# The causal mask of the diagonal score blocks: from a TensorE product into the scores' bank to a VectorE minimum over the exponentials

## The diff under test

The fifth matmul of the diagonal units is dropped. The table now holds 0 where a key lies behind its query and 3.0e38 elsewhere, and VectorE takes the minimum of the exponentials in PT and that table, in place, before the last product with V. A masked exponential becomes 0, every other one stays as it is. The planner gets the cost of the shorter score piece and a new VectorE piece (0.3 us, priority 0.1).

```diff
-        P.add("PE", ("S", n), 0.44 if is_diag(n) else 0.226, 1, [("qp", i)] +
+        P.add("PE", ("S", n), 0.226, 1, [("qp", i)] +
...
-        P.add("PE", ("PV", n), 0.228, 0, [("ex", n), ("vone", 0)] + vs +
+        if is_diag(n):
+            P.add("DVE", ("mk", n), 0.3, 0.1, [("ex", n)])
+        P.add("PE", ("PV", n), 0.228, 0, [("mk" if is_diag(n) else "ex", n), ("vone", 0)] + vs +
...
-        ident, negm = idb[:, 0:128], idb[:, 128:256]
+        ident, keep = idb[:, 0:128], idb[:, 128:256]
...
-                                       start=(x == 0 and m == 0), stop=(x == 1 and m == 1 and not is_diag(n)))
-                if is_diag(n):
-                    ins = e.matmul(B[:], lhsT=ident, rhs=negm.unsqueeze(1).to_broadcast([128, 4, 128]), start=False,
-                                   stop=True)
+                                       start=(x == 0 and m == 0), stop=(x == 1 and m == 1))
...
                 w.wait_ge(s_ex, n + 1)
+                if is_diag(n):
+                    w.wait_ge(s_mk, count["mk", n])
...
+            def mask(n):
+
+                Pt = PT[n % NPT]
+                w.wait_ge(d_const, 16)
+                w.wait_ge(s_ex, n + 1)
+                P3 = Pt[:].rearrange("p (a t) -> p a t", a=4)
+                e.tensor_tensor(out=P3, in0=P3, in1=keep.unsqueeze(1).to_broadcast([128, 4, 128]),
+                                op=ALU.min).then_inc(s_mk, 1)
...
+                elif kind == "mk":
+                    mask(*a)
...
-    tri = np.where(kk > qq, -30000.0, 0.0).astype(np.float32)
+    tri = np.where(kk > qq, 0.0, 3.0e38).astype(np.float32)
```

More of the change, by code:

```diff
@@ L565, in build_program @@
             "s_cdve"))
-        s_wcp, s_xcp, s_pw, s_ucb, s_W, s_bx, s_mx, s_pt, s_hm, s_mpw, s_tap, s_cpool, s_ones = (sem(n) for n in (
-            "s_wcp", "s_xcp", "s_pw", "s_ucb", "s_W", "s_bx", "s_mx", "s_pt", "s_hm", "s_mpw", "s_tap", "s_cpool", "s_ones"))
+        s_wcp, s_xcp, s_pw, s_ucb, s_W, s_bx, s_mx, s_pt, s_hm, s_mpw, s_tap, s_cpool, s_ones, s_mk = (sem(n) for n in (
+            "s_wcp", "s_xcp", "s_pw", "s_ucb", "s_W", "s_bx", "s_mx", "s_pt", "s_hm", "s_mpw", "s_tap", "s_cpool", "s_ones",
+            "s_mk"))
         def upto(keys):
```

## The computation

```python
P   = rmsnorm(x) @ W_in            # q | k | v | u | g
s   = einsum('bhiqd,bhikd->bhiqk', qblk, kt)      # i = 0, 1: the two maps
dist = qpos[:, None] - kpos[None, :]
s   = where(dist >= 0, s - slopes * dist, -inf)   # ALiBi and the causal mask
p   = softmax(s)
p   = p[:, :, 0] - lam * p[:, :, 1]
o   = einsum('bhqk,bhkd->bhqd', p, vt)
o   = rmsnorm(o) * (1 - lambda_init)
R   = rg_lru(conv4(u)) * gelu(g)
x   = x + concat(o, R) @ W_out
x   = x + square(relu(rmsnorm(x) @ W_up)) @ W_down
y   = rmsnorm(x)
```

## Baseline

| | |
|---|---|
| time, median | 1129.1 us |
| lowest run | 1128.66 us |
| profiled execution | 1126.27 us, span 1125.2 us |
| TensorE matmuls busy | 1077.7 us (96%) |
| VectorE busy | 598.4 us (53%) |
| ScalarE busy | 622.7 us (55%) |
| GpSimd busy | 273.7 us (24%) |
| mask matmul, line 783 | 32 of them, 381 ns each, first at 51.7 us, last at 641.1 us |
| chain that ended last | TensorE 75%, VectorE 10%, DMA 6%, issue 5% |

### Profiler output for the unedited kernel

How to read it: one execution, slowest core, us unless ns; L and a number is a source line. 1 busy time by engine, 2 the same in 40 slices (tenths; PEclk the granted TensorE clock), 3 DMA queues, 4 the chain that set the end, 5 groups by cost and what they waited for, 6 DMA issues and landing times.

```text
span 1125.2 us, 25573 instructions; the slowest of 8 cores (1118.2 to 1125.2 us)
## 1 busy us (share of the span) xinstructions
PE 1077.7 (96%) x9178; PEld 666.7 (59%) x9178; DVE 598.4 (53%) x1147; ACT 622.7 (55%) x924; POOL 273.7 (24%) x358
## 2 busy tenths in 40 slices
PE   9988989899999999998999999999999999999995
PEld 7555557577768576867777744444444544444443
DVE  3587868777767556664332343344347343333435
ACT  4558488898999889799889703030322311121221
POOL 2444354554444334234220000000005100000000
PEclk9999899999999999998999999999999999999998
DMA  9820020220110200444003084444448444444403
GB/s 279 266 39 2 8 32 6 35 39 2 15 25 3 39 2 1 77 77 150 3 10 69 11 216 75 75 75 75 75 75 225 75 76 76 75 75 75 75 1 150
DMA packets 11066, 77.69 MB, mean 69 GB/s; under 512 B 1216, under 2 KB 1216, under 8 KB 3008
## 3 DMA queue, kind: packets, MB, share of 16 engines
q0 software_dynamic: 7056, 44.31, 22.2%
q1 hardware_dynamic: 3744, 31.46, 8.1%
q10 hardware_dynamic: 144, 0.29, 0.1%
HBM read 111.97 MB, written 8.39 MB: 107 GB/s over the span
## 4 chain that ended last, share of the span: by engine, by line
PE 75%; DVE 10%; DMA 6%; issue 5%; ACT 2%; POOL 1%; DVEq 0%; SPq 0%; POOLq 0%; ACTq 0%
PE F L658 51%; PE O L801 9%; PE S L780 8%; DVE UC L1067 3%; PE F L725 2%; DMA V<-win 2%; DMA X<-xb 2%; DMA K<-win 2%; PE F L651 1%; DVE OC L1119 1%; PE F L731 1%; DVE UB L1057 1%; DVE JK L1133 1%; PE F L699 1%; DVE K L1203 1%
## 5 line engine op out<-in xcount | busy, mean ns | idle before, releaser
L900 ACT ACTIVATE PT<-S,CST 128x512 bf16<-128x512 f32 x512 | 325.5, 696 | 44.5 <-PE S L780 40.7
L801 PE MATMUL O<-V,PT 128*128 128x129 bf16 x2176 | 213.1, 222 | 8.3 <-ACT PT L900 5.5
L780 PE MATMUL S<-QP,K 128*128 128x128 bf16 x2176 | 210.9, 221 | 0.9 <-ACT PT L900 0.4
L801 PEld LDWEIGHTS O<-V,PT 128*128 128x128 bf16 x2176 | 153.4, 99 | 54.2 <-issue 20.4
L1171 DVE SCALAR_TENSOR_TENSOR R<-F,RBM 128x512 f32<-128x512 f32 x128 | 88.3, 691 | 148.3 <-PE F L658 148.0
L936 ACT ACTIVATE AM<-R 128x512 bf16<-128x512 f32 x64 | 40.2, 629 | 226.3 <-DVE R L1171 226.3
L780 PEld LDWEIGHTS S<-QP,K 128*128 128x128 bf16 x2176 | 147.1, 99 | 16.0 <-issue 5.7
L658 PE MATMUL F<-AM,WS 128*128 128x512 bf16 x640 | 154.1, 379 | 1.7 <-DVE X L1179 1.2
L658 PE MATMUL F<-LM,WS 128*128 128x512 bf16 x640 | 154.4, 379 | 0.0
L658 PE MATMUL F<-X,WIN 128*128 128x512 bf16 x512 | 130.9, 386 | 3.9 <-DVE K L1022 2.1
L658 PE MATMUL F<-HM,WS 128*128 128x512 bf16 x512 | 115.6, 379 | 0.0
(11 more groups left out here) (124 smaller groups left out, 1259.0 us busy)
## 6 DMA issues: line engine op xcount, KB each, us to landing
WS<-wml POOLq DMA_DIRECT2D x36, 1024.0 KB, 14.0
X<-xb POOLq DMA_DIRECT2D x12, 512.0 KB, 8.0
K<-win SPq DMA_DIRECT2D x4, 1024.0 KB, 18.9
X<-xo SPq DMA_DIRECT2D x2, 2048.0 KB, 13.0
K<-xo SPq DMA_DIRECT2D x2, 2048.0 KB, 14.7
yT<-X SPq DMA_DIRECT2D x4, 1024.0 KB, 6.7
yT<-K SPq DMA_DIRECT2D x4, 1024.0 KB, 3.9
RI<-xb SPq DMA_DIRECT2D x2, 1024.0 KB, 9.9
```

What stands on the lines that cost most here:

```text
L780: ins = e.matmul(B[:, c0:c0 + 128], lhsT=kT, rhs=Qp[:, q0:q0 + 128], start=(x == 0 and m == 0), stop=(x == 1 and m == 1 and not is_diag(n)))
L801: ins = e.matmul(O[:, m, o0:o0 + 129], lhsT=Pt[:, p0:p0 + 128], rhs=V[:, kb, h, :], start=(u == 0 and x == 0), stop=(x == 1 and is_diag(n)))
L900: ins = e.activation(out=Pt[:], in_=B[:], func=AF.Exp, bias=BT[:, col:col + 1], scale=0.125)
```

## Timing with the edit

The edit saved 1.0% of the run time.

The kernel after takes 1118.5 us (median; 1115.6 to 1118.87), beside 1130.65 us for the kernel before in the same comparison. The ratio is 0.9897 with a 95% interval of 0.9884 to 0.9910, so it is 1.03% or 11.6 us faster.

The account below looks back on a forecast made before the run. The prediction took TensorE's own matmul queue to bound the kernel where the change acts. From 1129.1 us it took 7.5 us for matmuls and added 1.5 us for waits: 1123.1 us, predicted as 1123.0, range 1115.0 to 1131.0 us.

Parts of the forecast that it names:

- The step that failed is the one on the order: Whole kernel: the new plan also moves other work, by a few us either way, with no sign given.
- TensorE's own queue ends there, not a wait: Across the attention: TensorE busy 93.0 of 105 us in VectorE's busiest stretch, 49.3 of 50 us further on.
- The matmuls: Diagonal units: 32 matmuls of 512 columns removed, each costing TensorE's queue 0.22 to 0.25 us, 7.0 to 8.0 us together.
- The price of the VectorE operation: Diagonal units: 11 to 22 us of added work on VectorE, idle 527 us; unfilled gaps cost 1 to 2 us.
- Its length: Each diagonal unit: one added VectorE operation of 128x512 bf16, estimated at 0.35 to 0.69 us.
- the 1.5 us for waits behind it: Between exponentials and each head's last product with the values: other matmuls mostly fill the gap; elsewhere 1 to 2 us.
- The way to the slower side: Convolution stages: some 25 masks behind convolutions each idle TensorE 1.25 us, giving 1153 us; slower by over 2%: chance 0.03.

## Looking back

### Why the prediction was right in its range and wrong in its sum

The prediction said 1123.0 us, between 1115 and 1131: faster by about 6 us, as 7.5 us of matmuls taken away less 1.5 us of waits for the new VectorE operation, with a new order that moves things "by a few us either way". Measured were 1118.5 us, 11.6 us faster (ratio 0.9897, 0.9884 to 0.9910). The direction and the range held. The sum behind them did not: the gain was 5.6 us larger than it gave, and it came that near only by luck, since larger errors in its terms cancel.

**The main cause is the order of the instructions, not the mask.** The change also gave the kernel's planner, which simulates the engines to fix the order of their instructions, other costs, and the planner made another order for all engines. With that order and the old mask matmul on TensorE left as it was, the kernel took 1112.07 us beside 1127.87 us, ratio 0.9867 (0.9850 to 0.9883): 15.0 us faster, more than the whole change. With one number of the planner alone, the cost of a diagonal unit set from 0.44 to 0.226, it took 1111.31 us, ratio 0.9864. In steps from before to after: new order -15.0 us, TensorE mask taken out of it -5.9 us, VectorE mask put in +9.3 us, together -11.6 us.

**The step that failed is the one on the order.** It was given "a few us" and no sign, and so 0 in the sum; it measured -15.0 us, the largest term. The prediction also said that TensorE's own queue ends there, not a wait, where TensorE stood idle 12 of the 105 us that it quoted from the start of the attention. The profile of before had room for a large term: TensorE, busy 96% of the span, was idle 47.5 us on the slowest core, and the longest idle stretch cost again. After that gap of 5.48 us the granted clock was 0.50 of full for the next 3 us and a group of four products took 0.39 us in place of 0.22. In the new order with the old mask TensorE's idle time fell by 7.8 us and its busy time, for the same work, by 5.2 us. A term that touches idle time of that size can be 10 us or more. What in the new order makes it faster stays open.

**The sign of that term could have been had from the planner.** With its cost at 0.24 in place of 0.226 the same kernel took 1123.67 us, 12 us more, though the planned work differs by 0.45 us, and the rows that the prediction quotes give no sign for such a move. But the end that the planner simulates ranks all four orders as measured: 1084.3 us for the order before, 1082.1 with 0.24, 1073.6 for the order of the change and 1072.9 with 0.226, beside 1127.9, 1123.7, 1112.1 and 1111.3 us with the TensorE mask. For the change it fell by 10.7 us, of which 6.8 us is the shorter score piece and 3.9 us the rest; measured were 5.9 us for the matmuls and 5.7 us for the rest, which is the order's 15.0 less the VectorE operation's 9.3. So the simulation had the sign and nearly the total, but the total in part by luck, for two large terms cancel in the rest.

**The matmuls: mechanism right, size off.** The 32 mask matmuls were said to cost TensorE 0.22 to 0.25 us each, 7 to 8 us in all, by the distance from start to start. Left out in the new order, with no mask in their place, they gave 5.9 us (ratio 0.9867 to 0.9815), 0.18 us each. Left out in the old order they gave 2.6 us (ratio 0.9977), 0.08 us each: TensorE's busy time fell by 4.0 us and its idle time rose by 2.3 us, so part of what was taken from the queue came back as waiting.

**The price of the VectorE operation was mis-sized most after the order.** Its length was well put: median 0.43 us, within the 0.35 to 0.69 us given, though a single one took up to 1.39 us. But the 1.5 us for waits behind it measured 9.3 us: in the new order the kernel took 1106.73 us without any mask, ratio 0.9815, against 0.9897 with the VectorE mask. TensorE's idle time is 5.5 us longer with it (46.2 for 40.7 us), its clock lower (0.9905 for 0.9931) and its busy time 2.4 us longer. The trace of after shows 6.1 us of direct waits in four places; the rest of the 9.3 us is not traced to a place. The longest of them, 4.19 us:

```profile
100.82 0.70 ACT L902 ACTIVATE PT<-S,CST 128x512 bf16<-128x512 f32 x1
101.19 3.70 POOL L1354 TENSOR_TENSOR RI<-RI,W 128x512 f32<-128x512 f32 x3
101.30 1.24 DVE L1115 COPY QP<-AM 64x256 bf16<-64x256 bf16 x1
102.55 1.21 DVE L1116 COPY QP<-AM 64x256 bf16<-64x256 bf16 x1
103.79 1.39 DVE L1085 TENSOR_TENSOR PT<-PT,CST 128x512 bf16<-128x512 bf16 x1
...
105.32 0.59 PE L803 MATMUL O<-V,PT 128*128 128x129 bf16 x4 [4.19 <-DVE PT L1085]
```

The bracket gives how long TensorE was idle and what ended it. The exponentials are done at 101.52 us. The mask stands behind two copies and starts at 103.79, and all three take a multiple of their usual time (medians 0.22 us for the first copy and 0.43 us for the mask) while GpSimd's products run beside them.

**The way to the slower side was real.** The prediction named masks stuck behind convolutions on VectorE and put the time at 1153 us. With the mask in VectorE and the order of before, which does not provide for it, the kernel took 1155.01 us, ratio 1.0232 (1.0215 to 1.0248), with 25.7 us of waits for the mask in 19 places. That the two times are so close is luck: only 6.3 us of the waits are for masks right behind a convolution, and 11.6 us for masks right behind a scan. In the planned order 4 masks hold TensorE up, for 6.1 us. That order was made with the new piece in the plan and with the shorter cost; which of the two spared the waits was not tried apart.

### What to carry to other kernels

Where a planner sets the order from costs, an edit to a cost is a change of its own, worth up to 15 us here. Read the end that the planner simulates before and after, and put it into the forecast. Then run the new order with the old work before crediting the new operation, since here the order gave 15 us and the exchanged operation likely took 3.4 us back. The best of the kernels that compute the mask is the old TensorE mask in a good order (1111 to 1112 us), so the whole change looks good by its order and not by its operation. And an operation moved from a full engine to a half idle one can cost more by the waits at its place in the chain than its estimate for them: here 9.3 us in all for 32 operations of 0.43 us.

### What the runs showed of the hardware

In one place of the kernel after, VectorE's bf16 operations with their operands in SBUF stretched while GpSimd ran its 128x512 f32 product of two tensors: a copy of 64x256 took 1.24 us where its median is 0.22 us, and the mask 1.39 us where its median is 0.43 us. The line of the copy in the kernel after (minimum, median and maximum ns):

```profile
L1115 DVE COPY QP<-AM x32: 205/219/2062, 48.8 to 561.9; 64x256 bf16<-64x256 bf16 x32
```

The Trainium skill, "SBUF — State Buffer", "Who interferes with whom", says that VectorE and GpSimd share a port pair that one of them holds for a whole instruction, and that copies, and operations of two SBUF inputs beside a GpSimd operation that reads SBUF, can contend for it. The trace agrees in kind: the three VectorE operations from 101.30 to 105.18 us go at about 1.2 to 1.4 us each beside three GpSimd products of 3.70 us in all, 1.23 us each, so about one VectorE operation to one product. The products kept their own length, whose median is 1.27 us. No run here took GpSimd's work away, so this was seen and not isolated.
